# First plain tile of a first-half feed-forward copied out of PSUM unscaled, and the opening orders of three engines dealt anew

## The edit

Tile 0 no longer waits in its banks for the root: ScalarE copies its four banks, unscaled, to where the scaled values went before (`copy_plain`), and VectorE multiplies them in place by `rs1` later (`scale_plain`). Tile 2 waits for those copies. The norm totals go to banks 7 and 2 and to later places in TensorE's order: the first after two units of tile 1's first half, the second after tile 1. The seven products start in banks 4 to 6 and not 0 to 2, so the first waits for the reading of tile 1 and no more for that of tile 2. The lists of ScalarE and VectorE up to the first product are reordered: weight units come earlier between squares and sums, and the second reciprocal comes after unit 11. The arithmetic is the same but for the two steps of tile 0's scaling.

```diff
--- before.py
+++ after.py
@@ -127,7 +127,14 @@
 NJ = J_OUT + 7 * HK
 HELD = 4
 INNER_POOL_LOWS = 4
-OUT_FIRST = 4 * ((NF - PLAIN) % 2)
+
+OUT_FIRST = 4 * (NF % 2)
+
+
+def product_bank(n, place):
+    return 4 * ((n + PLAIN) % 2) + place
+
+
 
 
 def unit_of(j):
@@ -741,7 +748,7 @@
                     split_lo(dve, n)
 
 
-        norm_bank = [[first_bank[6], first_bank[7]], [bank[4], bank[5]]]
+        norm_bank = [[first_bank[7], first_bank[2]], [bank[4], bank[5]]]
 
         @block.sync
         def _(sp):
@@ -942,6 +949,8 @@
 
                 pe.wait_ge(const_in, 16)
                 pe.wait_ge(first_added, 7 * (t + 1))
+                if t:
+                    pe.wait_ge(copied, 3)
                 pe.matmul(norm_bank[0][t], ones, first_acc[:, t, :], start=True, stop=True).then_inc(sum_ready, 1)
 
             def plain_tile(tile):
@@ -951,10 +960,10 @@
                         j = 4 * tile + i
                         if t == 0:
                             pe.wait_ge(*low_made(j))
-                        if tile >= 2 and i % 2 == 0:
-                            pe.wait_ge(summed, 4 * (tile - 2) + 2 * t + i // 2 + 1)
-                        elif t and tile == 1 and i % 2 == 0:
-                            pe.wait_ge(rms_ready, i // 2 + 1)
+                        if tile == 2 and i % 2 == 0:
+                            pe.wait_ge(copied, 2 * t + i // 2 + 1)
+                        if t and (tile, i) in ((1, 2), (2, 0)):
+                            pe.wait_ge(rms_ready, tile)
                         hi, lo = unit_slot(j)
                         for c in range(4):
                             k = 4 * (i % 2) + c
@@ -966,19 +975,19 @@
                             mm.then_inc(unit_done, 1)
                         elif i % 2:
                             mm.then_inc(group_done, 1)
-                    if tile + t == 1:
-                        first_norm_total(tile)
+                        if (tile, t, i) in ((1, 0, 1), (1, 1, 3)):
+                            first_norm_total(t)
 
             def product(tile, i):
 
                 j, n = seven_unit(tile, i), tile - PLAIN
                 place = INNER_BANK[i]
                 if i == P2:
-                    pe.wait_ge(copied, n + 1)
+                    pe.wait_ge(copied, 4 + n + 1)
                 elif i in (P7, P4, P3):
                     pe.wait_ge(summed, 4 * PLAIN + 6 * n + {P7: 1, P4: 3, P3: 4}[i])
                 elif n < 2:
-                    b = 3 * n + place
+                    b = product_bank(n, place)
                     pe.wait_ge(summed, 4 * max(t for t in range(PLAIN) if t % 2 == b // 4) + b % 4 + 1)
                 else:
                     pe.wait_ge(summed, 4 * PLAIN + 6 * (n - 2) + {P1: 2, P6: 5, P5: 6}[i])
@@ -988,7 +997,7 @@
                     if tile == PLAIN and i in T_ORDER:
                         pe.wait_ge(hs_ready, 16 + 4 * T_ORDER.index(i) + c + 1)
                     w = slice(c * P, (c + 1) * P)
-                    mm = passes(first_bank[3 * (n % 2) + place], hi[:, w], lo[:, w], hs_hi[:, i, c, :], hs_lo[:, i, c, :],
+                    mm = passes(first_bank[product_bank(n, place)], hi[:, w], lo[:, w], hs_hi[:, i, c, :], hs_lo[:, i, c, :],
                                 c == 0 and i in (P1, P6, P5), c == 3, True)
                 mm.then_inc(unit_done, 1)
 
@@ -1002,7 +1011,7 @@
                     if j == 0 and i >= 2:
                         pe.wait_ge(x_added, added_through(i - 2, d))
                     elif j == 0 and d == 0:
-                        pe.wait_ge(summed, 4 * PLAIN + 6 * (NF - PLAIN - 1) + (0 if OUT_FIRST else 2, 6)[i])
+                        pe.wait_ge(summed, 4 * PLAIN + 6 * (NF - PLAIN - 1) + (0, 6)[i])
                     w = slice(d * P, (d + 1) * P)
                     mm = passes(add_bank(i, d), hi[:, w], lo[:, w], u_his[m % HELD], u_los[m % HELD], j == 0, j == HK - 1)
                 mm.then_inc(unit_done, 1)
@@ -1038,7 +1047,7 @@
             mm.then_inc(xt_turned, 1)
             pe.wait_ge(*split_signal(B_K + 2))
             key_group(bank[6], B_K + 2, 0)
-            pe.wait_ge(copied, NF - PLAIN + 2)
+            pe.wait_ge(copied, 4 + NF - PLAIN + 2)
             key_group(bank[3], B_K + 1, 1).then_inc(block_done, 1)
             key_group(bank[7], B_K + 2, 1).then_inc(block_done, 1)
 
@@ -1423,7 +1432,13 @@
                 act.wait_ge(unit_done, seven_unit(tile, P1) + 1)
                 if n:
                     act.wait_ge(summed, 4 * PLAIN + 6 * n - 1)
-                act.activation(s_t, first_bank[3 * (n % 2)], ACT.Copy).then_inc(copied, 1)
+                act.activation(s_t, first_bank[product_bank(n, 0)], ACT.Copy).then_inc(copied, 1)
+
+            def copy_plain(t):
+
+                for b in range(2):
+                    act.wait_ge(*((unit_done, 2 * b + 2) if t else (group_done, b + 1)))
+                    act.activation(hidden_block(0, t) if b else a_t[t], first_bank[2 * t + b], ACT.Copy).then_inc(copied, 1)
 
             def round_hidden(m):
                 act.wait_ge(unit_done, hidden_slot_free(m))
@@ -1460,32 +1475,35 @@
                 round_input(k, 1)
                 round_input(k + 1, 1)
                 first_squares(2 + 3 * k // 4, 2 + 3 * (k + 2) // 4)
+            round_unit(act, 4)
             second_part(P5)
-            round_unit(act, 4)
+            round_unit(act, 5)
             first_squares(8, 12)
-            round_unit(act, 5)
-            first_squares(12, 15)
+            round_unit(act, 6)
+            copy_plain(0)
+            round_unit(act, 7)
+            first_squares(12, 16)
+            root(0, 0, rs1)
+            copy_plain(1)
             second_part(P7)
-            round_unit(act, 6)
-            round_unit(act, 7)
-            root(0, 0, rs1)
-            first_squares(15, 16)
             round_sum(P6)
+            round_unit(act, 8)
+            round_unit(act, 9)
+            round_unit(act, 10)
+            root(0, 1, rs1)
+            round_unit(act, 11)
             round_sum(P7)
-            root(0, 1, rs1)
-            round_unit(act, 8)
+            round_sum(P5)
+            round_sum(P4)
             silu(0, 0)
             silu(0, 1)
-            round_unit(act, 9)
-            round_sum(P5)
-            round_unit(act, 10)
+            round_unit(act, 12)
             silu(1, 0)
-            round_sum(P4)
-            round_unit(act, 11)
+            round_unit(act, 13)
             silu(1, 1)
-            for j in range(4 * (PLAIN - 1) + 4, J_SEVEN + 4):
+            for j in range(14, J_SEVEN + 4):
                 round_unit(act, j)
-                if j == J_SEVEN + 1:
+                if j == J_SEVEN + 2:
                     silu(PLAIN - 1, 0)
 
             for j in range(J_SEVEN, NJ):
@@ -1756,6 +1774,14 @@
                     to = hidden_block(tile, t) if b else a_t[t]
                     dve.tensor_tensor(to, first_bank[4 * (tile % 2) + 2 * t + b], rs1[:, t, :], ALU.mult).then_inc(summed, 1)
 
+            def scale_plain(t):
+
+                rooted(0, t)
+                for b in range(2):
+                    dve.wait_ge(copied, 2 * t + b + 1)
+                    to = hidden_block(0, t) if b else a_t[t]
+                    dve.tensor_tensor(to, to, rs1[:, t, :], ALU.mult).then_inc(summed, 1)
+
             def gate_hidden(tile, t):
                 dve.wait_ge(a_silu, tile * 2 + t + 1)
                 if tile < PLAIN:
@@ -1770,14 +1796,14 @@
             def after_product(tile, i):
 
                 n = tile - PLAIN
-                banks = [first_bank[3 * (n % 2) + b] for b in range(3)]
+                banks = [first_bank[product_bank(n, b)] for b in range(3)]
                 b0, b1 = (hidden_block(tile, t) for t in range(2))
                 dve.wait_ge(unit_done, seven_unit(tile, i) + 1)
                 if i == P1:
                     if tile > PLAIN:
                         gate_hidden(tile - 1, 1)
                 elif i == P6:
-                    dve.wait_ge(copied, n + 1)
+                    dve.wait_ge(copied, 4 + n + 1)
                     dve.wait_ge(uf_ready, 2 * tile)
                     dve.tensor_tensor(a_t[1], s_t, banks[1], ALU.add).then_inc(summed, 1)
                 elif i == P2:
@@ -1847,40 +1873,40 @@
             for t in range(2):
                 for k in range(KD):
                     rest_input(k, t)
-            add_first_squares(0, 8)
+            add_first_squares(0, 4)
             rest_unit(dve, 4)
+            add_first_squares(4, 8)
+            rest_unit(dve, 5)
             sum_hs(P5)
-            rest_unit(dve, 5)
+            rest_unit(dve, 6)
+            rest_unit(dve, 7)
             sum_hs(P6)
-            rest_unit(dve, 6)
-            add_first_squares(8, 15)
-            rest_unit(dve, 7)
-            add_first_squares(15, 16)
+            add_first_squares(8, 16)
+            root(0, 0, rs1)
             sum_hs(P4)
-            root(0, 0, rs1)
+            rest_unit(dve, 8)
+            rest_unit(dve, 9)
```

(22 more changed lines are left out.)

## What the kernel has to compute

```python
D_MODEL, SEQ, D_FF, RMS_EPS = 1024, 1024, 2816, 1e-6

def rms_norm(x, g):
    xf = x.astype(jnp.float32)
    y = xf * lax.rsqrt(jnp.mean(xf * xf, axis=-1, keepdims=True) + RMS_EPS)
    return (y * g.astype(jnp.float32)).astype(x.dtype)

def swiglu(h, w_in, w_out):
    a, b = jnp.split(h @ w_in, 2, axis=-1)
    return (jax.nn.silu(a) * b) @ w_out

x = x + 0.5 * swiglu(rms_norm(x, ffn1_norm[l]), ffn1_w_in[l], ffn1_w_out[l])
...
```

## Baseline

| | |
|---|---|
| time, median of 2 runs | 1027.13 us (1027.11 to 1027.14) |
| the profiled execution's own time | 1028.19 us |
| its span, slowest core (all cores) | 1026.4 us (1013.8 to 1026.4) |
| TensorE busy | 1000.5 us, 97% of the span |
| VectorE busy | 776.5 us, 76% |
| ScalarE busy | 444.6 us, 43% |
| GpSimd busy | 166.4 us, 16% |
| granted TensorE clock of that core | 0.990 |
| HBM read, written | 158.85 MB, 17.83 MB |

### Profiler output for the unedited kernel

The page is one execution under the profiler, slowest core; times in us unless marked ns, Lnnn a source line. Parts: engine busy times, 40 slices in busy tenths (PEclk is TensorE's granted clock), DMA queues, the critical chain, the costliest instruction groups (busy, mean ns, idle before and its releaser), DMA issues.

```text
span 1026.4 us, 12745 instructions; the slowest of 8 cores (1013.8 to 1026.4 us)
## 1 busy us (share of the span) xinstructions
PE 1000.5 (97%) x4512; PEld 796.2 (78%) x4512; DVE 776.5 (76%) x1044; ACT 444.6 (43%) x687; POOL 166.4 (16%) x119
## 2 busy tenths in 40 slices
PE   8979999999999999999999999999999999999998
PEld 5768888888888888887888878878779957547766
DVE  4995878878878878887788789989763464357887
ACT  6542332332333233243444545744502476237775
POOL 2102233232232232242000100430000012000000
PEclk9989999999999999999999999999999998999999
DMA  9201423223213314359999986522405876669996
GB/s 264 79 24 59 135 91 125 78 87 123 101 64 124 103 62 124 111 150 289 318 312 313 297 270 205 195 63 82 144 6 166 241 251 226 224 208 314 342 322 228
DMA packets 70673, 177.52 MB, mean 173 GB/s; under 512 B 7873, under 2 KB 8002, under 8 KB 70610
## 3 DMA queue, kind: packets, MB, share of 16 engines
q1 hardware_dynamic: 70432, 176.56, 54.0%
q10 hardware_dynamic: 178, 0.15, 0.1%
HBM read 158.85 MB, written 17.83 MB: 172 GB/s over the span
## 4 chain that ended last, share of the span: by engine, by line
PE 57%; DMA 19%; DVE 16%; issue 4%; ACT 2%; SPq 1%; POOL 0%; DVEq 0%; ACTq 0%
DMA raw<-in_weights 17%; PE pair L890 16%; PE pair L892 16%; PE pair L891 16%; PE pair L1106 3%; DVE wlo L727 2%; DVE unit_los L648 1%; DVE u_lo L1824 1%; PE pair L1315 1%; DMA us<-in_xT 1%; DVE unit_sums L633 1%; PE pair L1290 1%; DVE rs L1715 1%; DVE hs_sums L1737 1%; ACT whi L717 1%
## 5 line engine op out<-in xcount | busy, mean ns | idle before, releaser
L890 PE MATMUL pair<-hs_hi,unit_his 128*128 128x512 f32 x604 | 237.3, 393 | 5.8 <-DVE unit_los L648 3.6
L892 PE MATMUL pair<-hs_hi,unit_los 128*128 128x512 f32 x604 | 236.3, 391 | 0.0
L891 PE MATMUL pair<-hs_lo,unit_his 128*128 128x512 f32 x604 | 236.2, 391 | 0.0
L643 ACT ACTIVATE unit_his<-unit_sums 128x512 fp32r<-128x512 f32 x131 | 82.7, 632 | 199.4 <-PE pair L892 139.1
L890 PEld LDWEIGHTS pair<-hs_hi,unit_his 128*128 128x128 f32 x604 | 114.1, 189 | 32.2 <-DVE unit_los L648 4.4
L891 PEld LDWEIGHTS pair<-hs_lo,unit_his 128*128 128x128 f32 x604 | 114.2, 189 | 23.8 <-issue 0.2
L892 PEld LDWEIGHTS pair<-hs_hi,unit_los 128*128 128x128 f32 x604 | 114.0, 189 | 23.9
L727 DVE TENSOR_TENSOR wlo<-raw,whi 128x1024 fp32r<-128x1024 f32 x92 | 111.1, 1231 | 27.1 <-ACT whi L717 26.3
L717 ACT ACTIVATE whi<-raw 128x1024 fp32r<-128x1024 f32 x98 | 101.4, 1058 | 48.7 <-DMA raw<-in_weights 37.8
L890 PE MATMUL pair<-u_hi,unit_his 128*128 128x512 f32 x308 | 120.4, 391 | 2.0 <-DVE u_lo L1824 1.9
L892 PE MATMUL pair<-u_hi,unit_los 128*128 128x512 f32 x308 | 119.9, 389 | 0.0
(11 more groups left out here) (367 smaller groups left out, 1537.5 us busy)
## 6 DMA issues: line engine op xcount, KB each, us to landing
raw<-in_weights SPq DMA_DIRECT2D x184, 512.0 KB, 5.7
raw<-in_weights SPq DMA_DIRECT2D x134, 256.0 KB, 8.2
u_spill<-us SPq DMA_DIRECT2D x66, 256.0 KB, 2.2
u_raw<-u_spill SPq DMA_DIRECT2D x66, 256.0 KB, 8.5
us<-in_xT SPq DMA_DIRECT2D x8, 512.0 KB, 10.6
x<-in_xT SPq DMA_DIRECT2D x16, 256.0 KB, 9.4
memx<-in_memT SPq DMA_DIRECT2D x4, 256.0 KB, 9.9
out_x<-y_out SPq DMA_DIRECT2D x2, 256.0 KB, 2.0
```

Of the source, the lines that this page charges most:

```text
L643: act.activation(unit_slot(j)[0], unit_whole(j), ACT.Copy).then_inc(unit_hi, 1)
L890: pe.matmul(dst, w_hi, m_hi, start=first, stop=False, skip_group_check=goes_on)
L891: pe.matmul(dst, w_hi, m_lo, start=False, stop=False, skip_group_check=goes_on)
L892: return pe.matmul(dst, w_lo, m_hi, start=False, stop=last, skip_group_check=goes_on)
```

## On the chip

Run time went down by 0.64%.

The changed kernel took 1021.36 us (median of 12 runs) against 1027.51 us (median of 10) for the kernel before beside it; the ratio of the comparison is 0.9936, 95% interval 0.9918 to 0.9955. At 1027.5 us that is a gain of 6.6 us (4.6 to 8.4): faster, by less than 2%. Some runs of every kernel are slowed by a lower granted clock on one die or on both, and the medians here are over all runs, the ratios over the others alone, so that the two don't divide exactly. The forecast was 1018.0 us in a range of 1014.9 to 1022.3.

A forecast was written before the change was run, and what follows sets the result against it. The prediction took TensorE to bound the kernel, starved by VectorE where the change acts. Its sum was 1027.1 - 9.7 (gap regained) + 0.7 (new wait at the fourth product) = about 1018.0 us, range 1014.9 to 1022.3.

The forecast's parts named there:

- TensorE was starved by VectorE's backlog there: From 40 to 70 us, VectorE 92 to 100% busy: 47 matmul records missing, 10.2 us, part idle, part at lowered clock.
- the two waits named in the trace: TensorE's waits: 2.9 us for the square root blocking tile 1's bank, 3.6 us for weight units' low parts; both taken away.
- ScalarE's unscaled copies matter, because they free tile 0's banks by about 43 us: ScalarE, 20 to 55% busy, frees tile 0's banks by about 43 us, helping take the waits off the path.
- the clock would stay full: Tiles 1 and 2 run without a gap, so no lowered clock; some 9.7 of 10.2 us come back.
- a new wait of 0.7 us would come at the fourth product: VectorE's sum for the fourth product ends about one pass of 0.68 us too late; 0.7 us charged.
- The larger risk behind it: At the first products, VectorE's backlog costs as much as the old gap: about 1029 us; chance of slower 0.01.
- 9.0 us forecast: Whole kernel: 9.7 us regained from 40 to 70 us, less 0.7 us charged at the fourth product.
- the rest of the kernel simply shifts: After the changed stage, the remaining kernel should only move earlier, with no further term charged.

## Afterwards

### Why the prediction was right, and where it was not

The main cause of the gain is the order of VectorE's list: the low parts of the weight units 8 to 11, which TensorE needs to start tile 2, are made ahead of the second reciprocal and the scaling of tile 0. In the kernel before they stood behind them. With these four operations alone put behind the reciprocal again, the kernel ran at 0.9987 of the time before (0.9967 to 1.0007) instead of 0.9936, that is, 5.2 of the gained 6.6 us were lost, to one wait of 4.7 us for unit 8 and the slower matmuls behind it. No run moved these four operations alone in the kernel before, so what their place gives without ScalarE's new list and the later norm totals isn't shown.

**That TensorE was starved by VectorE's backlog there: right.** Before, 47 of 138 matmul records were missing from 40 to 70 us, 10.2 us of TensorE's time at 46 records in 10 us. After, 44, 44 and 46 stand there. VectorE's busy total didn't change (776.5 and 775.4 us): it had idle time at 70 to 90 us (7.34 and 5.08 of each 10 us busy), so there was room for work that could wait.

**That the two waits named in the trace were the cost: right, but they are one backlog and not two causes.** The wait of 2.9 us for the root came from order as well: in ScalarE's list the second root stood behind the rounding of sums that VectorE only finished at 55.2 us, though the norm total had been there since 48.2 us (start, length):

```profile
47.13 1.02 PE L945 MATMUL pair<-first_acc,cst 128*128 128x512 f32 x2
...
53.94 1.95 ACT L1396 ACTIVATE hs_hi<-hs_sums 128x512 fp32r<-128x512 f32 x3 [1.07 <-DVE hs_sums L1737]
55.80 0.67 ACT L1409 ACTIVATE rs<-pair,cols 128x512 f32<-128x512 f32 x1
```

Taking that wait away without moving the units lets TensorE arrive earlier at the next one: with the units' low parts put behind the second reciprocal in the kernel after, the root's wait was gone, TensorE had done tile 1 some 6 us earlier than in the kernel before, and unit 8 came only 4 us earlier, so its wait had grown from 2.8 to 4.7 us. In that run it was the length of a chain, the second norm total behind tile 1, its root, the reciprocal and the low part. VectorE's backlog alone would have made the wait at most 0.35 us shorter.

**That ScalarE's unscaled copies matter, because they free tile 0's banks by about 43 us: the banks came free then (all four by 41.9 to 44.3 us on the eight cores), but no run shows a gain from it.** The prediction put this beside the order as part of what takes the waits off the path. The kernel before with the copies alone ran at 1.0001 (0.9980 to 1.0023); the kernel after without them, with VectorE reading tile 0 out of its banks as before, ran at 0.9937 (0.9919 to 0.9955), against 0.9936 with them. In the new order, without copies, the first half was read at 53 us, 7 us before TensorE had done tile 1, and the second at 67.7 us, 3 us before TensorE came to it. What the copies do allow is a second norm total outside tile 1's banks; without them TensorE waited 0.8 us for the second root, and tile 4 came 0.9 us later, which is too little to tell in the total.

**That the clock would stay full: right.** Behind the waits of 2.9 and 2.8 us of the kernel before the granted clock fell (0.83 as a mean of 50 to 60 and of 60 to 70 us) and the next seven or eight matmuls started every 0.43 us, about twice the 0.23 us of the undisturbed stretches:

```profile
66.48 0.79 PE L890 MATMUL pair<-hs_hi,unit_his 128*128 128x512 f32 x1 [2.77 <-DVE unit_los L648]
67.07 0.63 PE L891 MATMUL pair<-hs_lo,unit_his 128*128 128x512 f32 x1
67.50 0.63 PE L892 MATMUL pair<-hs_hi,unit_los 128*128 128x512 f32 x1
```

That adds about 1.6 us behind each of the two. So 0.8 + 2.9 + 2.8 = 6.5 us of idle time cost 9.7 us, which is what tile 4 gained, 9.0 us, and the 0.7 us of the new wait ahead of it. In the Trainium skill, page "TensorE: Matmul & The Clock Gate", section "Wait — 56ns, not 53.3ns?", back-to-back matmuls of 512 columns start 426.7 ns apart at 1.2 GHz and 215.7 ns apart at 2.4 GHz; the trace agrees, with 0.43 us at the lower level and, a little above the page's figure, 0.23 us at the higher one. Waits of 0.7 and 0.8 us left the clock at 1.00.

**That a new wait of 0.7 us would come at the fourth product: right.** It is there with 0.74 us on every core, for the sum that VectorE makes for it. On the slowest core a second one of 0.48 us followed two tiles later. The larger risk behind it, VectorE's backlog at the first product, was real but was met by the products' new banks: with these put back to 0 to 2 and 3 to 5, the first product waited 2.9 us for VectorE and the ratio went from 0.9936 to 0.9956.

**The size: 9.0 us forecast, 6.6 us measured (4.6 to 8.4).** The stage itself gave what the sum said: tile 4 came 9.0 us earlier as a mean of the cores (111.95 us before, 102.98 after, at ScalarE's copy of tile 4's first product). That the rest of the kernel simply shifts holds in part. At tile 20 8.4 us were left (mean 416.90 and 408.49 us): the forecast charged VectorE's backlog with one wait, and 0.6 us more went after it, some of it in waits of 0.1 to 0.5 us for VectorE's sums (on the slowest cores TensorE has 439 matmul records from 100 to 200 us instead of 443). The other 1.8 us, from 8.4 to 6.6, are not clear of noise: 8.4 us is the end of the measured interval. In the three other runs that gained at tile 4, 8.0, 5.7 and 2.0 us there showed as 6.5, 4.5 and 1.3 us in the time, all short in the same direction, but each gain at tile 4 lies inside the interval of the gain in the time. The profiled executions don't settle it. From the kernel before to the kernel after, the slowest core's span is 9.3 us shorter (1026.4 and 1017.1 us), and the mean of the eight cores 6.3 us (1020.1 and 1013.7 us). The kernel before with the copies alone is level with it at tile 20 (416.83 us), and yet its cores end 3.9 us later as a mean (1024.0 us), so what comes after tile 20 varies by several microseconds that this change doesn't cause. Whether some of the gain is lost there stays open.

### What to carry to other kernels

When TensorE waits for one engine whose list is strictly in order, look at what stood directly ahead of the awaited operation and ask when that was needed: here four operations of 0.7 us stood behind a reciprocal of 3.3 us, done at 64.5 us, whose result TensorE first needed at 79.1 us, to begin tile 2's second half. Test the order by itself before building copies or buffers for it, and move the next consumer's wait too, since a closed hole brings every later deadline forward by its length. A wait costs more than its idle time where the clock falls behind it: 6.5 us of waits cost 9.7 us here.

### What the runs showed of the hardware

VectorE's additions of two SBUF operands slow down while GpSimd adds as well, and a reciprocal does not. In the kernel after (start, length, on GpSimd), GpSimd's four sums fell on the seven additions of squares:

```profile
41.34 1.53 POOL L640 TENSOR_TENSOR unit_sums<-raw,raw 128x512 f32<-128x512 f32 x1 [21.75 <-DMA raw<-in_weights]
43.02 1.56 POOL L640 TENSOR_TENSOR unit_sums<-raw,unit_sums 128x512 f32<-128x512 f32 x1
44.55 1.74 POOL L640 TENSOR_TENSOR unit_sums<-raw 128x512 f32<-128x512 f32 x1
46.25 1.76 POOL L640 TENSOR_TENSOR unit_sums<-raw,unit_sums 128x512 f32<-128x512 f32 x1
```

The seven additions took 9.08 us, four of them 1.58 to 1.61 us each and the other three 0.68 or 0.69 us, where seven of the same kind took 5.46 us in the kernel before without GpSimd beside them:

```profile
26.01 5.46 DVE L1820 TENSOR_TENSOR first_acc<-first_acc,first_sq 128x512 f32<-128x512 f32 x7
```

Before, the same four sums of GpSimd began beside the first reciprocal:

```profile
47.69 1.28 POOL L633 TENSOR_TENSOR unit_sums<-raw,raw 128x512 f32<-128x512 f32 x1 [28.76 <-DMA raw<-in_weights]
49.11 1.29 POOL L633 TENSOR_TENSOR unit_sums<-raw,unit_sums 128x512 f32<-128x512 f32 x1
```

```profile
47.37 3.34 DVE L1715 RECIPROCAL rs<-rs 128x512 f32<-128x512 f32 x1
50.63 4.61 DVE L1737 SCALAR_TENSOR_TENSOR hs_sums<-us,cols,hs_sums 128x512 f32<-128x512 f32 x4
```

There GpSimd's first sums took 1.28 and 1.29 us and the reciprocal its usual 3.34 us, and only the four sums of VectorE behind it, which read two operands, grew from 2.73 to 4.61 us (two of them took 1.58 and 1.78 us instead of 0.74). The Trainium skill, page "SBUF — State Buffer", section "Who interferes with whom", states that a VectorE instruction with two SBUF inputs contends with a GpSimd instruction that reads SBUF, because its second input comes through the interface that both share; the trace agrees. Moving VectorE's list also moved what it met on GpSimd: VectorE lost about 3.6 us to it in the kernel after (9.08 - 5.46) against 1.9 us before (4.61 - 2.73), and the forecast, which walked the new list with the durations of the old one, names no such cost.
